# Attention lists: another order of key blocks, bank by bank waits, norm 2 items in two parts

### Which function is being tuned?

```python
h = modulate(rmsnorm(x, norm1_g), sh1, sc1)
xr, gr, q, k, v = split(h @ w_in)
y_rnn = rg_lru_group(xr, gr, ...)
# attention in chunks of 64 frames: a chunk sees itself and the 8 chunks before it
s = einsum('bnqhd,bnkhd->bnhqk', q, kb) * scale + bias     # 8 heads of 64
p = softmax(where(valid, s, -1e30))
y_att = einsum('bnhqk,bnkhd->bnqhd', p, vb)
x = x + g1 * (concat([y_rnn, y_att]) @ w_out)
h = modulate(rmsnorm(x, norm2_g), sh2, sc2)
up = causal_dwconv(h @ w_up)
x = x + g2 * ((silu(ug) * uv) @ w_down)
return rmsnorm(x, final_g)
```

### What does the change do?

The key blocks of a list come in the order 4, 5, 3, 6, 2, 1, 7, 0 in place of 4, 0, 1, 2, 3, 5, 6, 7 (lists of four blocks keep 4, 5, 6, 7). The first values of a list wait for the copy and the logarithm of each bank just before the matmul into that bank. Of the 16 norm 2 items the first operation stands in step 66, 70, 74, ... and the second in the step after; from step 112 on both stand in the same step (112, 114, 115, 117). Before they stood together in steps 64, 67, ... 85 and 96, 99, ... 117.

```diff
--- before.py
+++ after.py
@@ -45,7 +45,7 @@
 STEPS = []
 for _qt in range(4):
     for _c in range(4):
-        _js = [4] + [_j for _j in (0, 1, 2, 3, 5, 6, 7) if 4 * _qt - 4 + _j >= 0]
+        _js = [_j for _j in (4, 5, 3, 6, 2, 1, 7, 0) if 4 * _qt - 4 + _j >= 0]
         for _i, _j in enumerate(_js):
             STEPS.append((_qt, _c, _i, _j, len(_js)))
 NP = len(STEPS)
@@ -85,7 +85,9 @@
 
 
 
-H2_AT = {ST_STEP(t) + 3 + 3 * kc: 8 * t + kc for t in range(2) for kc in range(8)}
+
+H2_MUL = dict(zip([66, 70, 74, 78, 82, 86, 90, 94, 98, 102, 106, 110, 112, 114, 115, 117], range(16)))
+H2_SUM = {k + 1 if k < 111 else k: i for k, i in H2_MUL.items()}
 KEND = NP + 8
 
 
@@ -598,12 +600,12 @@
             if first and g == 0:
                 e.wait_ge("rg_act", 5 * 7 + 2)
                 e.wait_ge("vones", 16)
-            elif first:
-                e.wait_ge("at_yc", 2 * g)
-                e.wait_ge("at_ln", 2 * g)
 
             p = pbuf[k % 4]
             for x, b in ((0, YB), (1, DB)):
+                if first and g > 0:
+                    e.wait_ge("at_yc", 2 * g - 1 + x)
+                    e.wait_ge("at_ln", 2 * g - 1 + x)
                 mm = h.matmul(psum[:, b * 512 + t0:b * 512 + t0 + n], vt[kb][:, c, 64 * x:64 * x + 128], p[:, x, 0:n], start=first, stop=last)
             mm.then_inc(sem["at_o"], 1)
 
@@ -1082,9 +1084,11 @@
                 e.wait_ge("h2_act", i - 19)
             e.wait_ge("op_dve", i + 1)
             h.scalar_tensor_tensor(ntmp[i % 4][:], xbm(t, kc), p_gm2[:, kc:kc + 1], rstd2[t % 2][:], ALU.mult, ALU.mult).then_inc(sem["nt_stt"], 1)
-            if t < 2:
-                e.wait_ge("nt_stt", i + 1)
-                h.tensor_scalar(h2[:, kc, cols(t)], ntmp[i % 4][:], sh2[:, kc:kc + 1], None, ALU.add).then_inc(sem["h2_dve"], 1)
+
+        def h2_sum(i):
+            t, kc = i // 8, i % 8
+            e.wait_ge("nt_stt", i + 1)
+            h.tensor_scalar(h2[:, kc, cols(t)], ntmp[i % 4][:], sh2[:, kc:kc + 1], None, ALU.add).then_inc(sem["h2_dve"], 1)
 
         for k in range(KEND):
             if k - 1 in MASKED:
@@ -1107,8 +1111,10 @@
                 e.wait_ge("at_r", g + 1)
                 e.wait_ge("at_yc", 2 * g + 2)
                 h.tensor_tensor(hy[:, 4 + g % 4, cols(g // 4)], yt[g % 2][:], lr[g % 2][:], ALU.mult).then_inc(sem["at_y"], 1)
-            if k in H2_AT:
-                h2_item(H2_AT[k])
+            if k in H2_MUL:
+                h2_item(H2_MUL[k])
+            if k in H2_SUM:
+                h2_sum(H2_SUM[k])
 
         for m in range(8):
             evict(24 + m)
```

### Where does the old version spend its time?

The page is one execution under the profiler, slowest core; times in us unless marked ns, Lnnn a source line. Parts: engine busy times, 40 slices in busy tenths (PEclk is TensorE's granted clock), DMA queues, the critical chain, the costliest instruction groups (busy, mean ns, idle before and its releaser), DMA issues.

```text
span 879.7 us, 11863 instructions; the slowest of 8 cores (875.3 to 879.7 us)
## 1 busy us (share of the span) xinstructions
PE 788.5 (90%) x4099; PEld 351.9 (40%) x4099; DVE 520.5 (59%) x616; ACT 427.3 (49%) x519; POOL 254.2 (29%) x193
## 2 busy tenths in 40 slices
PE   0348999999789989888999999999999999999993
PEld 0123445454333333333444444444444444444441
DVE  1537697756533476767877777777777722114243
ACT  1237467777776757638454454544545412113111
POOL 2002003331215343440544535445354350000001
PEclk9999999999999999999999999999999999999997
DMA  9999927966831104139743333433334099003732
GB/s 174 191 248 164 153 35 110 139 94 152 209 31 49 48 1 167 74 70 256 128 44 37 37 37 38 46 37 37 37 37 41 8 88 199 7 1 107 180 96 95
DMA packets 112185, 81.42 MB, mean 93 GB/s; under 512 B 71680, under 2 KB 91520, under 8 KB 112000
## 3 DMA queue, kind: packets, MB, share of 16 engines
q0 software_dynamic: 88608, 37.52, 36.8%
q1 hardware_dynamic: 23520, 43.15, 15.9%
HBM read 101.40 MB, written 16.78 MB: 134 GB/s over the span
## 4 chain that ended last, share of the span: by engine, by line
PE 78%; DVE 5%; DMA 5%; issue 4%; ACT 3%; POOL 2%; another core or an unknown queue 1%; DVEq 0%; ACTq 0%; POOLq 0%
PE psum L685 33%; PE psum L705 15%; PE psum L532 11%; PE psum L621 5%; DMA wring<-ada_w 5%; PE psum L607 3%; PE psum L586 2%; PE psum L589 2%; PE psum L535 2%; DVE yt L1102 1%; DVE xn L968 1%; PE psum L643 1%; PE psum L514 1%; DVE xb L1074 1%
## 5 line engine op out<-in xcount | busy, mean ns | idle before, releaser
L685 PE MATMUL psum<-h,uring 128*128 128x512 bf16 x1408 | 304.9, 379 | 2.6 <-ACT h L879 1.6
L685 PEld LDWEIGHTS psum<-h,uring 128*128 128x128 bf16 x1408 | 137.5, 98 | 169.6 <-issue 4.6
L705 PE MATMUL psum<-gbuf,wd 128*128 128x512 bf16 x704 | 156.8, 379 | 0.9 <-POOL gbuf L455 0.5
L532 PE MATMUL psum<-hy,wring 128*128 128x512 bf16 x512 | 115.9, 385 | 9.1 <-DMA wring<-w_in 7.1
L455 POOL TENSOR_TENSOR gbuf<-cg,cv 128x1024 bf16<-128x1024 f32 x44 | 103.9, 2363 | 21.0 <-DVE cv L1133 20.5
L705 PEld LDWEIGHTS psum<-gbuf,wd 128*128 128x128 bf16 x704 | 68.7, 98 | 84.4 <-issue 1.8
L912 ACT ACTIVATE cg<-psum,prm 128x1024 f32<-128x1024 f32 x44 | 53.0, 1204 | 92.0 <-PE psum L685 92.0
L863 ACT ACTIVATE pbuf<-psum 128x1024 bf16<-128x1024 f32 (+1 forms) x112 | 77.0, 701 | 42.4 <-PE psum L589 41.6
L1146 DVE SCALAR_TENSOR_TENSOR x2b<-psum,prm,x2b 128x512 f32<-128x512 f32 x32 | 23.8, 750 | 116.5 <-PE psum L705 111.1
L839 ACT ACTIVATE sq<-x2b 128x512 bf16<-128x512 f32 x32 | 20.1, 630 | 134.5 <-DVE x2b L1146 134.4
L445 POOL DMA_DIRECT2D uring<-w_up x44 | 39.8, 905 | 150.1 <-PE psum L685 150.1
(11 more groups left out here) (107 smaller groups left out, 830.4 us busy)
## 6 DMA issues: line engine op xcount, KB each, us to landing
wring<-ada_w POOLq DMA_DIRECT2D x12, 1024.0 KB, 11.3
uring<-w_up POOLq DMA_DIRECT2D x44, 256.0 KB, 4.4
xn<-xT SPq DMA_DIRECT2D x8, 1024.0 KB, 16.5
xb<-xT SPq DMA_DIRECT2D x8, 1024.0 KB, 9.1
x2d<-xb SPq DMA_DIRECT2D x8, 1024.0 KB, 7.0
x2b<-x2d SPq DMA_DIRECT2D x8, 1024.0 KB, 13.6
outT<-x2b SPq DMA_DIRECT2D x32, 256.0 KB, 3.4
wd<-w_down POOLq DMA_DIRECT2D x8, 704.0 KB, 25.3
```

The costliest lines, as they stand in the source:

```text
L532: mm = h.matmul(bank(i % 3), w[:, kc, mc * 128:(mc + 1) * 128], hy[:, kc, cols(t)], start=kc == 0, stop=kc == 7)
L685: mm = h.matmul(bank(b), uring[n % NU][:, kc, :], h2[:, kc, cols(t)], start=kc == 0, stop=kc == 7)
L705: mm = h.matmul(bank(d % 4), wd[m][:, kc, :], gbuf[kc][:, cols(t)], start=kc == 0, stop=kc == NFC - 1)
```

### How long did it take before?

| what | value |
|---|---|
| median of 3 executions | 881.72 us (881.62 to 882.57) |
| the profiled execution's own time | 881.41 us |
| its span on the slowest core (core 1) | 879.7 us |
| spans of all cores | 875.3 to 879.7 us |
| TensorE matmuls, busy | 788.5 us (90%) |
| VectorE, busy | 520.5 us (59%) |
| ScalarE, busy | 427.3 us (49%) |
| GpSimd, busy | 254.2 us (29%) |
| mean granted TensorE clock of core 1 | 0.982 |

### What was predicted before the run?

TensorE, issuing in order, was taken to set the stage's time; -7.8 (waits), -2.0 (clock), +1.8 (longer end) and +0.5 (exponentials) sum to -7.5 us, so 874.2 us, range 870.0 to 878.5.

### Faster or slower?

Faster: a run takes 1.2% less time than it did.

The changed kernel takes 871.42 us against 882.14 us for the kernel before on the same chip: a ratio of 0.988 with a 95% interval of 0.9863 to 0.9897. Timed again on another chip beside two of the experiments it takes 873.08 us against 884.60 us, a ratio of 0.9865 (0.9845 to 0.9884). In the profiled execution the spans of the cores are 866.1 to 869.1 us (875.3 to 879.7 before). Executions in which some cores had a lower granted clock and a longer span are not compared: one of the changed kernel (894.77 us), two of the kernel before (958.64 and 1024.07 us) and all six of one experiment (895.56 to 897.85 us), of which only the stages ahead of the drop are used.

The account below looks back on a forecast made before the run.

Parts of the forecast that it names:

- The waits that go, 7.8 us: TensorE, full steps: memset waits fall from 6.7 to 1.5 us, second-copy waits from 3.1 to 0.5; 7.8 us go.
- The clock, 2 us back: Behind long memset waits: granted clock of 0.81, 0.85 and 0.74 costs about 3.0 us; 2 us of it return.
- The prediction's own 3.0 us: Estimated cost of the lower clock in three stretches of 5 us: 5 x (0.19 + 0.15 + 0.26).
- The bank-wise wait: At a list's first values: they begin one copy earlier; with wider scores, second-copy waits fall from 3.1 to 0.5 us.
- a loss of 0.5 us from wider exponentials beside the logarithms: ScalarE early in a list, including six steps before output tiles: wider exponentials meet two logarithms, adding an estimated 0.5 us.
- The longer end, 1.8 us: Stage end: two items in steps 114 and 115 precede the last hy, not one; its wait grows 4.3 to 6.1 us.
- The strongest way to the other side: ScalarE's wide exponentials in logarithm steps hold scores 0.9 us in each of 12 lists: 10.8 us, 885 us; slower 0.06.
- The prediction's price of one item, 0.74 + 1.07 us: One more norm 2 item on VectorE ahead of the last hy costs 0.74 + 1.07 = 1.8 us, exposed.

### Why was the prediction right, and which of its terms were off?

The prediction was 874.2 us (870.0 to 878.5) and a faster kernel; 871.42 us was measured, a ratio of 0.988. The cause it named is the one that the runs show. The main cause of the gain is that TensorE, which issues scores, output tile and values in order, no longer stands still behind the two copies at the end of each list: its waits between the first output tile and the last values fell from 10.1 to 2.1 us, and the clock that had fallen behind the two longest of them stayed up, so that this part took 111.1 us in place of 122.9. Of these 11.8 us the waits are 8.0 and the clock is the rest, 3.8 us. The new order alone took it to 115.6 us (whole kernel 876.76 against 883.99 us), the parted norm 2 items alone also to 115.6 us (879.25 us), both together to 111.3 us.

- **The waits that go, 7.8 us.** Right in size: 8.0 us, and the rest left at the memset was 1.1 us where 1.5 was foretold. The prediction gave this to the later place of the first masked block and to the halved item ahead of its memset together, and it took both: with the order alone the memset waits were still 5.6 of 6.7 us, with the items alone 2.4 us. At the second copy it named two reasons, the bank-wise wait and the wider scores ahead of the first values. The wide scores alone did it, 3.1 to 0.2 us: the first values start 1.84 us behind the last ones of the list before with either order, but TensorE is ready for them at 1.56 us in the old order and at 1.84 us in the new one. With block 5 alone moved up, and narrow blocks behind it, it was ready at 1.45 us, 4.5 us of waits stayed at the first values and the kernel took 879.12 against 882.18 us.
- **The clock, 2 us back.** Too small by almost half. After the two waits of over 2 us the granted clock had been 0.74 to 0.92 for ten microseconds, and the mean of the stage was 0.97. Every kernel of this study whose longest memset wait was 0.9 us or less had 1.00 in that part on the profiled core; the two with 2.1 and 2.3 us had 0.97. What the waits do not explain of the 11.8 us is 3.8 us, and with block 5 alone moved up, where the waits of this part summed to 10.0 us as against 10.1 but none was over 0.9 us, it was 3.6 us shorter: that is the clock alone. The prediction's own 3.0 us left out a fourth stretch, 0.92 from 370 to 375 us, and then it counted only two thirds of them.
- **The bank-wise wait.** It was to help in every list. Alone it gave a ratio of 0.9991 (0.9982 to 1.0001): the copy's wait fell from 3.1 to 0.4 us and the memset's behind it grew from 6.7 to 8.9 us. Its use is in the first four lists, where no output tiles fill the time. There the prediction had a loss of 0.5 us from wider exponentials beside the logarithms; the part ahead of the first output tile went from 28.5 to 27.1 us instead. The loss is real: where both have two stretches of low clock, the new order alone takes 29.3 us against 28.5. The bank-wise wait gives as much back (28.5 to 27.8 us alone), and the gain is a stretch of low clock less, about 1.5 us: with the order but without this wait, cores with one such stretch take 27.7 us and cores with two 29.2 us. The prediction had no clock in this part. Without this wait the whole kernel took 874.80 us against 873.08 us, a difference that the timing alone does not settle.
- **The longer end, 1.8 us.** Right in kind, too small: the wait for the last `hy` went from 4.3 to 6.9 us, and the part from the last values to the up projection from 23.4 to 26.3 us. The wait itself is 2.6 us of it. The prediction counted one more item ahead of `hy`; VectorE's timeline of the changed kernel shows two effects (start us, us, instruction):

```profile
359.94 1.61 DVE L1086 SCALAR_TENSOR_TENSOR ntmp<-xb,prm,rstd 128x512 f32<-128x512 f32 x1
...
361.65 0.49 DVE L1091 TENSOR_SCALAR h<-ntmp,prm 128x512 bf16<-128x512 f32 x1
362.06 0.68 DVE L1105 COPY yt<-psum 64x512 f32<-64x512 f32 x1
362.76 0.69 DVE L1106 COPY yt<-psum 64x512 f32<-64x512 f32 x1
363.49 0.75 DVE L1076 SCALAR_TENSOR_TENSOR xb<-psum,prm,xb 128x512 f32<-128x512 f32 x1
364.16 0.74 DVE L1086 SCALAR_TENSOR_TENSOR ntmp<-xb,prm,rstd 128x512 f32<-128x512 f32 x1
...
365.00 1.07 DVE L1091 TENSOR_SCALAR h<-ntmp,prm 128x512 bf16<-128x512 f32 x1
...
366.00 1.75 DVE L1086 SCALAR_TENSOR_TENSOR ntmp<-xb,prm,rstd 128x512 f32<-128x512 f32 x1
367.85 0.49 DVE L1091 TENSOR_SCALAR h<-ntmp,prm 128x512 bf16<-128x512 f32 x1
368.25 0.68 DVE L1113 TENSOR_TENSOR hy<-yt,lr 128x512 bf16<-128x512 f32 x1
```

The item in step 112 holds the first copy until 362.06 us, though ScalarE could begin on the same bank at 360.58 us. And of the two items behind the eviction the second, at 366.00 us, is the one that was not there before. With the last four items moved behind `hy` its wait fell to 2.6 us and the kernel still took 0.9891 of the time before, because 3.2 and 0.8 us of waits came up behind it: on the slowest core VectorE's work bounds this end, wherever the items stand. The clock has a share here too. With the order alone, where the wait for `hy` is 4.3 us on every core, this part took 23.1 to 23.5 us on the three cores with a shorter stretch of low clock and 24.1 to 24.7 us on the five with a longer one.

- **The strongest way to the other side.** ScalarE, with wide exponentials beside the logarithms, was to hold the scores for 10.8 us. It held them for 0.7 us in the changed kernel from 240 us on.

The sum: 0.2 us more from the waits, 1.8 more from the clock, 1.9 more ahead of the first output tile and 1.1 less at the end make 2.8 us more gain than the 7.5 us foretold, so 10.3 us; the three parts give the same (1.4 + 11.8 - 2.9), and the median fell by 10.7 us. Most of what was missed is the clock, 1.8 us in the middle and about 1.5 us ahead of it. No lucky cancellation was needed for the range: three of the four misses go the same way, and only the 1.1 us at the end works against them.

### What carries over to other kernels?

Where one engine issues in order, ask of each wait what stands ahead of the releaser in its own queue, and then what the waiting engine could do meanwhile: here one half of the gain came from halving the other work in VectorE's queue, the other from giving TensorE wide blocks while the banks are emptied. Shortening the first of two successive waits is worth next to nothing while the second ends at the same time (3.1 to 0.4 us at the copy, 6.7 to 8.9 at the memset). Time each part alone and in pairs, and cut the traces into stages: two parts that looked like 7.2 and 4.7 us were worth the same 7.3 us in the stage that they were made for, and work pushed to the end of a stage came back there as a longer wait. Look at every core and not only at the slowest: a median between two groups of cores, here 27.7 and 29.2 us, is the time of none, and what divided the groups was a stretch of low clock. And look for the longest wait as well as the sum: with block 5 alone moved up, the breaking up of two waits of 2.1 us won 3.6 us in the middle with the sum of the waits unchanged.

### What did the runs show of the hardware?

Among the full steps, memset waits of 2.1 and 2.3 us of TensorE were followed by a lower granted clock on every core of two kernels, and many waits of up to 0.9 us left it at 1.00. How long the clock stays low does not follow from the wait alone. In the kernel before it was 0.66 for one stretch of 5 us behind the wait of 4.3 us, and 1.00 in the next; with the order alone, behind the same 4.3 us, it was 0.50 and 0.85 on the profiled core; behind the wait of 6.9 us it was 0.64 and 0.68. Nor is a long wait needed or enough: before the first output tile, where TensorE is less busy, the clock of the kernel before fell behind waits of at most 0.9 us, and with the last items behind `hy` a wait of 2.5 us on core 0 left it at 1.00. The kernel before, ahead of the first output tile:

```profile
245.00:250.00 5.00, 3.39 (x20) 1.34 (x18) 2.33 (x7) 4.41 (x8) 0.00 (x0) 0.80 0.21 23
```

These values are means of the full clock and its lower level of 1.2 GHz; 0.50 is the lower level throughout. In the changed kernel the weight loads of the 128x512 matmuls then start 0.42 us apart:

```profile
369.47 0.15 PEld L623 LDWEIGHTS psum<-gg,wring 128*128 128x128 bf16 x1 [0.27 <-issue]
...
369.89 0.15 PEld L623 LDWEIGHTS psum<-gg,wring 128*128 128x128 bf16 x1 [0.27 <-issue]
```

The Trainium skill, page "TensorE: Matmul & The Clock Gate", section "Wait — 56ns, not 53.3ns?", gives 426.7 ns from start to start for 512 columns at the low level and 215.7 ns at the high one; the 0.42 us of this trace agree with the first. Such a long wait can therefore cost more than itself.

VectorE's operations took longer where one of GpSimd's was running when they began (changed kernel, core 7, 250 to 400 us): the product `hy` 0.68 us without and 0.71 to 1.76 us with it, `ntmp` 0.62 to 0.75 us without and 1.61 to 1.75 us with it, `h2` 0.49 and 1.07 us. The Trainium skill, page "SBUF — State Buffer", section "Who interferes with whom", says that a VectorE instruction with two inputs in SBUF contends with a GpSimd instruction that reads SBUF, and that a `tensor_scalar` can do so in its two-port mode; the trace agrees in kind. The prediction's price of one item, 0.74 + 1.07 us, was thus one of several: the item ahead of `hy` at 366.00 us took 1.75 + 0.49 us.
